# One-core encoder layer: the router's order of work, its h2 rows and its logits rearranged

## The diff under test

x is added for all four tiles before any row of h2 is made. VectorE makes the h2 rows of tiles 0 and 1; those of tiles 2 and 3 are scaled by ScalarE (`scale_row`) and multiplied and shifted by GpSimd. The eight products of a logit become two rounds in four column groups of TensorE (`logit_parts`), a copy by ScalarE (`parts`) and a product with a summing constant (`logit`). The choice is made in two batches of two tiles (`choose`). The second keep_clock has three matmuls in place of five. The slots after the first 16 are numbered (`number_slots`: the lines from place to `places(place)`, moved unchanged into a function) and counted after the first expert's gate and up. One of the first four low parts is GpSimd's. The diff, cut to its core:

```diff
 ROUTER = [("wo0.0", "v", 0), ("wo0.1", "v", 1), ("wo1.0", "v", 2), ("wo1.1", "v", 3),
-          ("x1T0.0", "s", 0), ("x1T0.1", "s", 1), ("wo2.0", "v", 4), ("wo2.1", "v", 5),
-          ("x1T1.0", "s", 2), ("x1T1.1", "s", 3), ("logit0", "v", 0), ("wo3.0", "v", 6), ("wo3.1", "v", 7),
-          ("x1T2.0", "s", 4), ("x1T2.1", "s", 5), ("logit1", "v", 1), ("x1T3.0", "s", 6), ("x1T3.1", "s", 7),
-          ("logit2", "v", 2), ("logit3", "v", 3), ("rank", "v", 0), ("ids", "v", 1), ("ids_more", "v", 7)]
+          ("x1T0.0", "s", 0), ("x1T0.1", "s", 1), ("wo2.0", "v", 4), ("wo2.1", "v", 5), ("wo3.0", "v", 6),
+          ("wo3.1", "v", 7), ("x1T1.0", "s", 2), ("x1T1.1", "s", 3), ("part0", "s", 0), ("x1T2.0", "s", 4),
+          ("x1T2.1", "s", 5), ("part1", "s", 1), ("logit0", "v", 0), ("x1T3.0", "s", 6), ("x1T3.1", "s", 7),
+          ("part2", "s", 2), ("logit1", "v", 1), ("part3", "s", 3), ("logit2", "v", 2), ("logit3", "v", 3),
+          ("rank", "v", 0), ("ids", "v", 1), ("ids_more", "v", 7)]
...
-        hot_place = placed_over("hot_place", "hm", 0, [P, 2 * TT, P])[:, :, :]
+        hot_place = placed_over("hot_place", "inout", 3072, [P, 2 * TT, P])[:, :, :]
...
             for t in range(TT):
-                sp.wait_ge(h2_dve, t + 1)
+                if t < TPR:
+                    sp.wait_ge(h2_dve, t + 1)
+                else:
+                    sp.wait_ge(h2_pool, t - TPR + 1)
                 store_h2(t)
...
+            def logit_parts(t):
+                wait_bank(pe, f"part{t}")
+                wait_emptied(pe, f"x1T{t}.1")
+                for i in range(2):
+                    for g in range(4):
+                        k = 2 * g + i
+                        mm = pe.matmul(bank(f"part{t}", P)[g * QUAD:(g + 1) * QUAD, :],
+                                       scaled_flat[t // TPR][:, 20 * k:20 * k + QUAD], h2T[:, t % 2, k, :],
+                                       start=(i == 0), stop=(i == 1))
+                mm.then_inc(psum_full, 1)
             def logit(t):
-                name = f"logit{t}"
-                wait_bank(pe, name)
-                wait_emptied(pe, f"x1T{t}.1")
-                product(name, bank(name, 20), lambda k: h2T[:, t % 2, k, :],
-                        lambda k: scaled_w[:, t // TPR, k, :], KD)
+                wait_bank(pe, f"logit{t}")
+                wait_emptied(pe, f"part{t}")
+                pe.matmul(bank(f"logit{t}", 20), parts_out[:, t % 2, :], const("add"), start=True, stop=True
+                          ).then_inc(psum_full, 1)
             pe.wait_ge(merged_ready, 8)
             last_quarter(0)
@@ -1172,21 +1205,26 @@
             turn_x1(0, 0)
             turn_x1(0, 1)
             last_quarter(2)
+            last_quarter(3)
             turn_x1(1, 0)
             turn_x1(1, 1)
             pe.wait_ge(scaled_ready, 1)
-            logit(0)
-            last_quarter(3)
+            wait_emptied(pe, "shift_all")
+            logit_parts(0)
             turn_x1(2, 0)
             turn_x1(2, 1)
-            logit(1)
+            logit_parts(1)
+            logit(0)
             turn_x1(3, 0)
             turn_x1(3, 1)
+            logit_parts(2)
+            logit(1)
+            logit_parts(3)
             logit(2)
             logit(3)
             keep_clock(3, bank("x1T3.1"), xbuf[:, 0, 0:COLS])
             pe.wait_ge(counting_ready, 1)
-            pe.wait_ge(onehots_ready, 1)
+            pe.wait_ge(onehots_ready, 2)
...
-            keep_clock(5, bank("x1T3.1"), xbuf[:, 0, 0:COLS])
+            keep_clock(3, bank("x1T3.1"), xbuf[:, 0, 0:COLS])
...
             turn_x(0, 1)
-            token_numbers("ids_more", hot_more, 5, 2 * MAX_PAIRS - N_EXP)
             expand(None, 0, GATE, True)
             expand(None, 0, UP)
+            token_numbers("ids_more", hot_more, 5, 2 * MAX_PAIRS - N_EXP)
             turn_x(1, 1)
...
+            def parts(t):
+                wait_full(act, f"part{t}")
+                if t >= 2:
+                    wait_full(act, f"logit{t - 2}")
+                act.activation(parts_out[:, t % 2, :], bank(f"part{t}", P), ACT.Copy).then_inc(act_emptied, 1)
+            def scale_row(t):
+                act.wait_ge(rstd_ready, t + 1)
+                act.activation(h2[:, t, :], xbuf[:, t, :], ACT.Copy, scale=small[:, 40 + t:41 + t]
+                               ).then_inc(row_scaled, 1)
+            x1_square(0)
+            empty_x1(0, 0)
+            empty_x1(0, 1)
+            x1_square(1)
+            x1_square(2)
+            empty_x1(1, 0)
+            empty_x1(1, 1)
+            parts(0)
+            empty_x1(2, 0)
+            empty_x1(2, 1)
+            scale_row(2)
+            parts(1)
+            x1_square(3)
+            empty_x1(3, 0)
+            empty_x1(3, 1)
+            parts(2)
+            parts(3)
+            scale_row(3)
...
-            act.wait_ge(h2_dve, TT)
+            act.wait_ge(h2_dve, TPR)
+            act.wait_ge(h2_pool, TPR)
             for h in range(2):
                 high_half(None, h, GATE, h, 1 if h == 0 else None)
-            act.wait_ge(xT_full, 1)
-            empty_x()
-            wait_emptied(act, "ids")
             act.wait_ge(h2_stored, 16 * TT)
             act.wait_ge(zeros_stored, 16)
             high_half(None, 2, UP, 0, 1)
-            wait_full(act, "ids_more")
             high_half(None, 3, UP, 1)
+            act.wait_ge(xT_full, 1)
+            empty_x()
             act.wait_ge(half_used, first_count(GATE, 1) + 1)
             silu(0)
             high_of(1, 1, GATE, 0, 1)
...
             add_x(0)
             add_x(1)
-            rstd(0)
+            add_x(2)
+            add_x(3)
+            for t in range(3):
+                rstd(t)
             h2_rows_out(0)
-            add_x(2)
-            rstd(1)
+            logit_out(0)
             h2_rows_out(1)
-            logit_out(0)
-            add_x(3)
-            rstd(2)
-            h2_rows_out(2)
             logit_out(1)
-            rstd(3)
-            h2_rows_out(3)
-            logit_out(2)
-            logit_out(3)
-            wait_emptied(dve, "logit3")
             dve.wait_ge(late_landed, 16)
...
+            def choose(first):
+                tiles_ = slice(first, first + 2)
+                quads = 2 * (N_GRP + 1)
+                cols = slice(20 * first, 20 * first + 40)
+                l4 = by_quad(route[:, cols])
+                four = [P, quads, PER_GRP, PER_GRP]
...
+            wait_emptied(dve, "logit1")
+            choose(0)
+            rstd(3)
+            logit_out(2)
+            logit_out(3)
+            wait_emptied(dve, "logit3")
+            choose(2)
...
+            def number_slots():
...
             low_half(0, 0, GATE, 0)
+            low_half(1, 1, GATE, 1)
+            low_half(3, 3, UP, 1)
             split_x(0)
-            low_half(1, 1, GATE, 1)
+            number_slots()
             number_tiles()
-            low_half(2, 2, UP, 0)
-            low_half(3, 3, UP, 1)
             weigh_choices()
             low_of_tile(1, 1, GATE, 0)
             gated(0, 0, first_count(UP, 1))
...
+            pool.wait_ge(norm2_landed, 16 * 2 * REQS)
+            for t in range(TPR, TT):
+                pool.wait_ge(row_scaled, t - TPR + 1)
+                link(pool.tensor_tensor(h2[:, t, :], h2[:, t, :], scale2[:, t // TPR, :], ALU.mult))
+                pool.tensor_tensor(h2[:, t, :], h2[:, t, :], shift2[:, t // TPR, :], ALU.add).then_inc(h2_pool, 1)
             def gather(q, idx):
                 pool.indirect_dma_start(xs[:, q, :], None, h2_rows, bass.IndirectOffsetOnAxis(ap=idx, axis=0),
@@ -2407,6 +2491,10 @@
             wait_emptied(pool, "ids")
             gather(0, ids[:, 0:1])
             gather(1, ids[:, 1:2])
+            pool.wait_ge(half_split, POOL_LOW + 1)
+            pool.tensor_tensor(low_of(UP, 0), half_of(UP, 0), half_high[POOL_LOW].bitcast(F32), ALU.subtract
+                               ).then_inc(low_pool, 1)
             for s in (2, 3):
...
+    add = np.zeros((P, 20), f)
+    for c in range(P):
+        if c % QUAD < 20:
+            add[c, c % QUAD] = 1.0
+    put(EARLY, early, "add", add)
```

More of the change, by code:

```diff
@@ L71 @@
 GAINS = 48
+POOL_LOW = 2
 QUAD = 32
@@ L76 @@
 EARLY = {"ident": (0, 128), "maskL": (128, 256), "maskU": (256, 256), "cos": (512, 256),
-         "sin": (768, 256), "perm": (1024, 128), "pick": (1152, 2), "one": (1154, 1), "sum": (1155, 128)}
-EARLY_W = 1283
+         "sin": (768, 256), "perm": (1024, 128), "pick": (1152, 2), "one": (1154, 1), "sum": (1155, 128),
+         "add": (1283, 20)}
+EARLY_W = 1303
 LATE = {"tri": (0, 128), "ones": (128, 128), "iota": (256, 128), "iota4": (384, 4), "tokid": (388, 4),
@@ L382, in hybrid_layer @@
         h2T = hmf.rearrange("p (b k t) -> p b k t", b=2, k=KD)
+        parts_out = early[:, P:3 * P].rearrange("p (b t) -> p b t", b=2)
         hTf = inout[:, :]
@@ L490, in hybrid_layer @@
         h2_dve = sem("h2_dve")
+        h2_pool = sem("h2_pool")
+        row_scaled = sem("row_scaled")
```

(79 more changed lines are left out.)

## The program it belongs to

```python
x = x + g1 * (merged @ w_out)
h2 = rms_norm(x, norm2_g) * (1 + sc2) + sh2
g_logits = t @ rg_w + rg_b            # t: h2 as 512 rows; 4 groups
grp = argmax(g_logits)
e_logits = (t @ re_w + re_b)          # 16 experts, 4 in each group
top_v, top_i = top_k(e_logits of the chosen group, 2)
out = sum over experts of weight * ((silu(t @ w_gate[e]) * (t @ w_up[e])) @ w_down[e])
x = x + g2 * out
```

## The kernel as it stood

| what | value |
|---|---|
| time, median of 3 runs | 776.04 us (774.86 to 776.65) |
| span of the profiled execution | 775.8 us |
| TensorE (PE) busy | 709.9 us (92%) |
| VectorE (DVE) busy | 518.1 us (67%) |
| ScalarE (ACT) busy | 401.4 us (52%) |
| GpSimd (POOL) busy | 172.3 us (22%) |
| chain that ended last | PE 67%, DVE 11%, issue 10%, ACT 5%, SP's queue 4% |
| GpSimd's subtraction of 128x1024 (L2354), mean of 49 | 2440 ns |
| VectorE's subtraction of 128x2048 (L2241), mean of 48 | 2290 ns |
| ScalarE's copy of 128x2048 (L1532), mean of 48 | 1916 ns |

### Its profile

The page is one execution under the profiler, slowest core; times in us unless marked ns, Lnnn a source line. Parts: engine busy times, 40 slices in busy tenths (PEclk is TensorE's granted clock), DMA queues, the critical chain, the costliest instruction groups (busy, mean ns, idle before and its releaser), DMA issues.

```text
span 775.8 us, 9948 instructions
## 1 busy us (share of the span) xinstructions
PE 709.9 (92%) x3694; PEld 564.7 (73%) x3694; DVE 518.1 (67%) x655; ACT 401.4 (52%) x488; POOL 172.3 (22%) x107
## 2 busy tenths in 40 slices
PE   3889999999999999999999899999999999999800
PEld 3567677777888788888888577888888888888600
DVE  2635653802545445887128799999999999999537
ACT  4432225223645636323225278777777777777323
POOL 0003233333223132359640100000011000000040
PEclk9999999999999999999998799999999999999965
DMA  9992677758415522575803599999999999994163
GB/s 314 298 284 75 183 235 241 244 161 233 123 28 207 146 82 70 202 221 201 325 0 123 187 419 378 374 405 389 393 410 393 395 405 388 388 392 168 74 230 122
DMA packets 79615, 192.22 MB, mean 248 GB/s; under 512 B 14350, under 2 KB 55574, under 8 KB 73436
## 3 DMA queue, kind: packets, MB, share of 16 engines
q1 hardware_dynamic: 72196, 169.86, 62.1%
q0 software_dynamic: 4272, 11.31, 4.0%
q10 hardware_dynamic: 3112, 10.59, 3.4%
HBM read 179.10 MB, written 16.83 MB: 253 GB/s over the span
## 4 chain that ended last, share of the span: by engine, by line
PE 67%; DVE 11%; issue 10%; ACT 5%; SPq 4%; DMA 2%; POOLq 0%; POOL 0%; DVEq 0%; ACTq 0%
PE psum L819 53%; PE psum L903 2%; ACT xbuf L1443 2%; SPq L671 2%; ACT xbuf L1451 2%; PE psum L1224 2%; PE psum L936 2%; SPq L638 2%; PE psum L1077 1%; DVE moe_low L2241 1%; PE psum L889 1%; DVE xbuf L1874 1%; DVE stat L1879 1%; DMA slot<-ada_w 1%; PE psum L1100 1%
## 5 line engine op out<-in xcount | busy, mean ns | idle before, releaser
L2354 POOL TENSOR_TENSOR low_ring<-front_ring,high_ring 128x1024 fp32r<-128x1024 f32 x49 | 119.4, 2440 | 262.1 <-ACT high_ring L1348 262.1
L1348 ACT ACTIVATE high_ring<-front_ring 128x1024 fp32r<-128x1024 f32 x51 | 53.9, 1056 | 172.7 <-PE psum L819 121.0
L2241 DVE TENSOR_TENSOR moe_low<-front_ring,half_high 128x2048 fp32r<-128x2048 f32 x48 | 109.3, 2290 | 12.5 <-ACT half_high L1532 12.2
L819 PE MATMUL psum<-h_low,high_ring 128*128 128x512 f32 x288 | 107.2, 390 | 0.0
L819 PE MATMUL psum<-half_high,xsT_low 128*128 128x512 f32 x256 | 102.1, 399 | 2.7 <-DVE moe_low L2241 1.4
L819 PE MATMUL psum<-half_high,xsT_high 128*128 128x512 f32 x256 | 100.3, 392 | 0.0
L819 PE MATMUL psum<-moe_low,xsT_high 128*128 128x512 f32 x256 | 100.2, 391 | 0.0
L1532 ACT ACTIVATE half_high<-front_ring 128x2048 fp32r<-128x2048 f32 x48 | 91.7, 1916 | 12.0 <-PE psum L819 9.8
L819 PE MATMUL psum<-h_high,low_ring 128*128 128x512 f32 x224 | 91.2, 407 | 1.2 <-DVE low_ring L1742 1.2
L819 PE MATMUL psum<-h_high,high_ring 128*128 128x512 f32 x224 | 87.4, 390 | 0.0
L2241 DVE TENSOR_TENSOR moe_low<-slots,half_high 128x2048 fp32r<-128x2048 f32 x32 | 73.1, 2287 | 1.0 <-ACT half_high L1532 0.9
(11 more groups left out here) (314 smaller groups left out, 1277.4 us busy)
## 6 DMA issues: line engine op xcount, KB each, us to landing
front_ring<-w_down SPq DMA_DIRECT2D x16, 2048.0 KB, 10.6
front_ring<-w_in SPq DMA_DIRECT2D x34, 512.0 KB, 6.1
xbuf<-ada_w SPq DMA_DIRECT2D x32, 512.0 KB, 4.4
slot<-w_gate SPq DMA_DIRECT2D x8, 2048.0 KB, 10.4
front_ring<-w_up SPq DMA_DIRECT2D x8, 2048.0 KB, 10.4
slots<-w_up SPq DMA_DIRECT2D x8, 2048.0 KB, 10.8
slots<-w_gate SPq DMA_DIRECT2D x8, 2048.0 KB, 10.2
y_rows<-inout ACTq DMA_DIRECT2D x16, 512.0 KB, 10.6
```

The lines of the kernel that those rows point to most:

```text
L819: mm = pe.matmul(out, lhs(a, k), rhs(b, k), start=(start and k == 0 and a == 1), stop=(stop and k == count - 1 and (a, b) == (0, 0)))
L1348: act.activation(dst, src.rearrange("p (k n) -> p k n", k=KD), ACT.Copy).then_inc(high_ready, 1)
L2241: dve.tensor_tensor(low_of(slot, h), half_of(slot, h), half_high[place].bitcast(F32), ALU.subtract).then_inc(low_dve, 1)
L2354: pool.tensor_tensor(low, src, high.bitcast(F32), ALU.subtract).then_inc(low_ready, 1)
```

## Measured

New time over old: 1.0113, so slower.

The changed kernel takes 784.85 us (median of 4 runs, 784.29 to 784.96) against 775.99 us before (774.86 to 776.65): 8.9 us slower, ratio 1.0113 with a 95% interval of 1.0099 to 1.0128. The forecast was 774.5 us with a range of 771.8 to 777.3.

The account below looks back on a forecast made before the run. One chain of VectorE, TensorE and the gather bounds the time around the change, TensorE from the second expert on. First transposes 3.5 to 4.5 us earlier, mostly given back, net about 1.5 us: 774.5 us, range 771.8 to 777.3.

Parts of the forecast that it names:

- the choice at about 425.5: Router: two h2 rows, some 5 us, leave VectorE, so the choice of experts ends at about 425.5 instead of 430.3.
- the date at which a store can start: GpSimd's two new rows: four passes of 2.4 us, the last ending near 428.5, so tile 3's store ends as gather could start.
- the late count: After the first up: VectorE waits for ids_more until near 453, splitting the second slot's x at 457.6; before, 458.8.
- its slower case: First gate: shorter keep_clock leaves TensorE idle, then at 1.2 GHz, costing 2.5 us or more; 777.9 us; slower by over 0.2%: 0.22.
- Later slots and their loads: From the second expert on TensorE bounds the time; the router's saving counts only if it survives until then; no size given.

## Afterwards

### Why the prediction was wrong

The prediction said 774.5 us, 1.5 us faster. The kernel took 784.85 us, 8.9 us slower (ratio 1.0113, 1.0099 to 1.0128).

**The main cause of the miss, and the largest single cost, is contention between GpSimd and VectorE.** Two rows of h2 were taken from VectorE, some 5 us of its work in the run-up to the choice of experts. GpSimd got them, as four passes of 2.3 us or more over 128x1024, and while it made them VectorE stood for 7.7 us inside four instructions that the path to the end runs through (3.23 and 3.25 us in place of 1.28 and 1.23; 1.79 and 2.35 in place of 0.20 and 0.17). With GpSimd's passes cut to 8 columns the kernel took 777.2 us, 7.6 us less. With GpSimd as busy on rows that nobody waits for, it took 784.2 us again. With the rows given back to VectorE it took 782.3, 2.6 us less: the move cost more than it saved. The Trainium skill says it in "SBUF — State Buffer", section "SBUF: two separate sides": VectorE instructions with two SBUF inputs and GpSimd instructions that read SBUF compete for one pair of ports, which one of them holds for its whole instruction while the other fully blocks. The trace agrees: an 8-column instruction of VectorE lasted until the end of GpSimd's pass, 2.35 us, and a reduction with one input, begun 0.15 us into such a pass, kept its 0.42 us.

**The step that failed** is "I expect the choice at about 425.5". It took 5 us from VectorE's list and left the rest of the list at its old durations; GpSimd's passes of 2.4 us were counted only as the date at which a store can start. The choice ended at 432.0 us, 31.0 us after the first addition to x and not the 23 of the forecast (425.5 less 402.6). Without the standing the 23 were right: with the passes cut, it ended after 23.2. The trace before held the warning, some 30 us ahead of the router. VectorE's and GpSimd's timelines of the kernel before, at 369 to 372 us:

```profile
369.79 2.26 DVE L2035 TENSOR_SCALAR chosen<-mvb 128x16 fp32r<-128x16 f32 x1
```

```profile
369.17 2.84 POOL L2354 TENSOR_TENSOR low_ring<-front_ring,high_ring 128x1024 fp32r<-128x1024 f32 x1
```

Sixteen columns in 2.26 us, ending 0.04 us behind GpSimd's pass (369.17 + 2.84 = 372.01), and with a single tensor operand. The same section of "SBUF — State Buffer" counts VectorE's 2-port perf modes among what takes the shared ports; that this one ran in such a mode, no run here shows.

**That the late count gives most of the gain back was right as a mechanism, and too small as a term.** VectorE's fixed order puts the later slots' ids, now counted after the first up, ahead of the low part and the gating that TensorE needs next. VectorE stood 7.4 us for them and TensorE 3.2 us for the gated tile. With that one instruction moved behind the gating, the kernel took 781.9 us, 2.9 us less. The forecast had up end near 452 and VectorE split the second slot's x at 457.6, 19.2 us after first transposes near 438.4; before it was 16.4 us, and measured were 21.4 us (464.98 less 443.59). So the forecast gave back some 3 us, and the trace 5.6 us from the first transposes to those of the third expert slot. Contention alone therefore doesn't explain the outcome: with GpSimd's passes cut, the first transposes came 5.6 us earlier than before, counted from the first addition, 5.7 us were lost behind them, and the kernel took 777.2 us, still 1.7 us more than the kernel before. The forecast's own sum also gives 1.2 us (458.8 less 457.6), not the 1.5 that it took.

**The clock, which the prediction kept for its slower case, came true in the profiled execution.** The granted clock was 0.51 from 445 to 450 us, where the gate begins, and gate and up took 13.93 us; with five matmuls in the second keep_clock they took 11.23. The term of the slower case was 2.5 us, and the difference is 2.7. It wasn't in the forecast's sum; and the 777.9 us of that case are more than its terms give (774.5 and 2.5 are 777.0, and 777.5 with up at 455). What this stage costs in the timed executions stays open: with five matmuls they took 784.66 us, 0.2 us less, an interval of about 2 us to either side, and keep_clock then held the transposes back by 0.7 us. Time and clock do go together in executions of one and the same kernel: with GpSimd's passes cut and the later ids taken behind the gating, four took 770.7 to 771.3 us at a mean granted clock of 0.967 to 0.969, four 773.4 to 773.7 at 0.965 to 0.967, and two 776.2 and 776.8 at 0.960. The kernel before had a mean of about 0.965, the changed kernel 0.955 to 0.957. Which stage has the lower clock in a timed execution isn't on record.

**The sum** over the two stages of the profiled execution: up to the first transposes 5.0 us of work saved, 7.7 lost by standing, 2.6 us slower (42.5 against 39.9 us); from there to the transposes of the third expert slot 5.6 us slower (34.9 against 29.3), the late count and the clock. That is 8.2 us, beside 8.9 in the times; the two needn't agree closely, as each trace is one execution, and that of the kernel before was by about 2 us a long one. The split of the 5.6 us is only in part measured: with the later ids taken behind the gating the stage took 31.4 us, with five matmuls in keep_clock 32.0. With both the contention and the wait for the ids taken away the kernel took 773.5 us, 1.9 us under the one before as timed beside it. But it left most of two rows of h2 unmade, so it shows what the two costs are worth and not that a complete kernel gets there.

**Later slots and their loads** were no issue: from the transposes of the third expert slot on, the traces of before and after both need 304 us.

### What to carry to other kernels

Before moving elementwise work to GpSimd, look at what VectorE does at that moment: with two operands in SBUF (here once with one), each of its instructions, however small, can last as long as GpSimd's pass (8 columns in 2.35 us here). The cheapest test is to look in the trace before for small VectorE instructions with odd durations that end where a GpSimd pass ends. When work is moved later to be out of the way, look at what comes behind its consumer in that engine's fixed order; move the consumer too.

### What the runs showed of the hardware

- VectorE instructions on 8, 16 and 40 columns took 2.35, 2.26 and 1.79 us beside a GpSimd pass, and 0.17 to 0.20 us alone for those of 8 and 40. A reduction of 160 columns to 40 with one input, begun 0.15 us into a GpSimd pass, kept its 0.42 us.
- The standing goes both ways: GpSimd's pass at 418.66 us took 3.21 us beside VectorE's passes, and 2.34 us when it had started first. VectorE's pass ended at 419.67, GpSimd's at 421.87, VectorE's next at 422.95: they took turns.
- The logits' 16 half products in four column groups took 0.65 us of TensorE, where 16 with 128 weight columns took 1.86. VectorE's wait of 1.54 us for the last logit went with it, but the choice, now in two batches of 4.5 us together in place of one of 3.2, ended no earlier (27.9 against 27.8 us after the first addition, with VectorE making all rows).
- GpSimd's gather instruction was longer where VectorE made a low part of 128x2048 at the same time: the first gather took 1.05 us in the kernel before, beside short VectorE instructions, and 2.23 us in the changed kernel, beside two low parts. It lies in the path there; what it costs wasn't tested.
